# Sparse attention: scores between the halves of a chunk, compression's chunks last and gathered from the accumulator, its batches in pairs

## The chip, the cores and the metric

The kernel runs on one core of a Trainium2 chip. The metric is the device time of one execution in microseconds, as the median of several runs. The engines that matter are TensorE (PE, matmuls), VectorE (DVE), ScalarE (ACT), GpSimd (POOL) and SyncE (SP), which issues the weight loads. Each engine works through its own queue in order; they meet at semaphores, counters on which an instruction waits.

## What is computed

Two transformer-like blocks run one after the other on a sequence of 256 tokens with 1024 features, all in fp32. The change touches only the sparse attention of the second block. Cut to it, the reference is:

```python
k_c, v_c, k_s, v_s, k_w, v_w = split(rms_norm_2(h, kv_norm) @ kv_w, 6)          # 4 groups of 64 each
def compress(t, pe, w1, w2):                                                     # 15 windows of 32 tokens, step 16
    blocks = t[:, blk_idx] + pe[:, None, :]
    return silu(blocks.reshape(B, n_cmp, G, CMP_LEN * d) @ w1) @ w2
kc, vc = compress(k_c, cmp_pe_k, ...), compress(v_c, cmp_pe_v, ...)
proj = x @ w_in;  q = proj[..., :1024];  gate = sigmoid(proj[..., 1024:])        # 16 heads, 4 per group
p_c = masked_softmax(q @ kc + bias, dist_c >= 0);   o_c = p_c @ vc               # compressed
p_s = masked_softmax(q @ k_sel + bias, causal);     o_s = p_s @ v_sel            # selected blocks
p_w = masked_softmax(q @ kwin + bias, in_window);   o_w = p_w @ vwin             # window
o = gate0 * o_c + gate1 * o_s + gate2 * o_w
return o @ w_out
```

With 256 tokens there are 4 blocks of 64 to select from and up to 16 are taken, so all of them are, and the window of 512 covers the sequence: both of these branches are causal attention over all tokens, each with its own K and V.

## The kernel before

**Weights.** All weights pass as 190 chunks of 1 MB (128 partitions x 2048 numbers) through four `raw` slots that SP loads. Each fp32 product is made of three fast ones: ACT's `split_hi` (line 342) rounds a chunk to `wh`, DVE's `split_lo` (line 350) makes the rest `wl` = `raw` - `wh`, and PE multiplies `wh` with both parts of the activations and `wl` with the high part. `split_hi` of a chunk waits till PE is done with the chunk four earlier, whose slot it takes (`mm_done`), `split_lo` waits for `split_hi` (`hi_ready`), and PE for `split_lo` (`lo_ready`). In a layer's list `stage_hi(n)` and `stage_lo(n)` are these splits for the n-th chunk of the layer; chunks 14 on belong to the output product. A chunk's product (`product_t`, `product_n`; inner matmuls at lines 369 and 405 to 409) is 48 matmuls of 256 columns. Products land in two accumulators by turns, acc0 and acc1: `claim` waits until the one of two chunks ago was copied out (`acc_out`).

**The stage.** The 14 chunks of sparse attention are, in order, `kc`, `vc` (K and V that are compressed), `ks`, `q0`, `kw`, `vs`, `q1`, `vw`, `q2`, `ck0`, `ck1`, `cv0`, `cv1` (the weights of compression), `q3`. ACT copies a query chunk out of the accumulator (`q_take`), DVE the others: `t2_take` (K, V to compress, through a buffer `t2`, line 1465, and from there into the windows' high and low parts `rgh`, `rgl`, lines 1473 to 1481), `kv_take` (line 1487), `raw_take` (`ck`, `cv` results into `cmp_s`, line 1494).

**Batches.** Attention goes in twelve batches: s0 to s3 (selected), w0 to w3 (window), c0 to c3 (compressed), one per group of four heads. Of each, PE makes the scores (`scores_of`, line 1930), DVE adds the bias and finds the maxima (`scores_take`, line 1529, into `ns` and `negmax`), ACT makes eight exponentials (`exps_of`, line 993), DVE scales them to gated probabilities (`probs_take`, lines 1542 to 1554), PE transposes them (`probs_turn`, line 1959; three banks of four), ACT copies these out (`turned_out`, line 1008, into `npt`), and PE multiplies with V (`values_of`, line 1986). Scores and turns use four "work" banks of PSUM in rotation (`nsa_work_banks`): a score bank is free when the maxima are found (`n_max`), a turn's bank when ACT has copied it (`n_pt`).

**What sets the order.** There is no scheduler: the work of each engine is a list written by hand, and each queue runs as it is written. The lists of PE, DVE and ACT for this stage are what the change rewrites. In PE's list before, a batch's scores often stand right ahead of the turn of the batch before, and whole chunks lie between these pairs. Of POOL's list the bias copies, three clears and the loads count.

Of the kernel before, what the change touches and what calls it, by code (L numbers as in the profile page):

```python
# [24 lines left out]
P = 128  # L25
SEQ = 256
# [52 lines left out]
for _name, _n in PHASES:  # L79
# [4 lines left out]
NSA_CHUNKS = ("kc", "vc", "ks", "q0", "kw", "vs", "q1", "vw", "q2", "ck0", "ck1", "cv0", "cv1", "q3")  # L84
NSA_CHUNK = {n: START["nsa"] + i for i, n in enumerate(NSA_CHUNKS)}
NSA_GROUP = {n: GROUP["nsa"] + i for i, n in enumerate(("kc", "vc", "ks", "q0", "kw", "vs", "q1", "vw", "q2", "ck",
                                                        "cv", "q3"))}


NSA_BATCHES = ("s0", "w0", "s1", "w1", "s2", "w2", "s3", "c0", "w3", "c1", "c2", "c3")  # L90
NSA_NTH = {b: i for i, b in enumerate(NSA_BATCHES)}
NSA_BIG = [b for b in NSA_BATCHES if b[0] != "c"]
NSA_TURNS = {b: sum(3 if a[0] != "c" else 1 for a in NSA_BATCHES[:i]) for i, b in enumerate(NSA_BATCHES)}


NSA_STEPS = (("S", "s0"), ("T", "s0"), ("S", "w0"), ("S", "s1"), ("T", "w0"), ("S", "w1"), ("T", "s1"), ("S", "s2"),
# [3 lines left out]


def nsa_work_banks():

    uses, freed = {}, [("norm_lo", 36 + 2 * KT)] * 4
    n = 0
    for stage, b in NSA_STEPS:
        uses[stage, b] = []
        for j in range(3 if stage in "ST" and b[0] != "c" else 1):
            uses[stage, b].append((n % 4,) + freed[n % 4])
            freed[n % 4] = {"S": ("n_max", NSA_NTH.get(b, 0) + 1), "T": ("n_pt", NSA_TURNS.get(b, 0) + j + 1),  # L110
                            "PV": ("y_sum", int(b[1:] or 0) + 1), "turn": ("cmp_hid", 6), "w2": ("kct_out", 1)}[stage]
# [46 lines left out]
def build(nc, io):  # L158
    with ExitStack() as ctx:
# [7 lines left out]
        sb("pad_weights", [P, 480])  # L167
        raw = sb("raw", [P, SLOTS, CHUNK])
        wh = sb("wh", [P, SLOTS, CHUNK], F32R)
        wl = sb("wl", [P, SLOTS, CHUNK], F32R)  # L170
        x = sb("x", [P, TT, D])
        hx = sb("hx", [P, KT, 2, SEQ], F32R)
        hh, hl = hx[:, :, 0, :], hx[:, :, 1, :]
# [21 lines left out]
        sb("pad_arena", [P, 40])  # L195
# [8 lines left out]
        def arena_after(used, *tensors):  # L204
            with ExitStack() as scope:
# [26 lines left out]
        (ksw, vsw, nbias, cbias, nq, kcb, gate_n, gate_f, peb, hidk, pe_in) = arena(  # L232
            ("ksw", [P, 2, 2, SEQ], F32), ("vsw", [P, 2, TT, CW], F32), ("nbias", [P, 2, 4, SEQ], F32),
            ("cbias", [P, 4, TT, 4, N_CMP], F32), ("nq", [P, 4, 2, SEQ], F32), ("kcb", [P, 2, HD], F32),
            ("gate_n", [P, TT, 48], F32), ("gate_f", [48, SEQ], F32), ("peb", [P, 2, 2], F32), ("hidk", [P, 2, 60], F32),
            ("pe_in", [P, 2, 16, 2], F32))
        after_small, after_npt, after_kv = 29 * 1024, 47 * 1024, 63 * 1024
        ns, npt = arena_after(after_small, ("ns", [P, 2, 6 * CW], F32), ("npt", [P, 3, 512], F32))
        t2, w_gate, wgh, wgl = arena_after(after_small, ("t2", [P, GROUPS, SEQ], F32), ("w_gate", [P, KT, 48], F32),
                                           ("wgh", [P, KT, 48], F32R), ("wgl", [P, KT, 48], F32R))  # L240
        kvh, kvl, rgh, rgl = arena_after(after_npt, ("kvh", [P, KT, SEQ], F32R), ("kvl", [P, KT, SEQ], F32R),
                                         ("rgh", [P, 2, 16, 62], F32R), ("rgl", [P, 2, 16, 62], F32R))

        cp, vcb, he, ysum = arena_after(after_npt, ("cp", [P, 4, TT, 4, 32], F32), ("vcb", [P, 2, 2, P], F32),
                                        ("he", [P, 2, 2, 2, P], F32), ("ysum", [P, 2, 512], F32))
        cst, = arena_after(after_npt + 6 * 1024, ("cst", [P, 4, SEQ], F32))
        cmp_s, = arena_after(after_kv, ("cmp_s", [62, 2, CW], F32))
# [53 lines left out]
        cb_out, cleared = sem("cb_out"), sem("cleared")  # L301
# [69 lines left out]
        def product_t(pe, c, g, ah, al, ready=None):  # L371

            c, g = (c if isinstance(c, At) else At(c)), (g if isinstance(g, At) else At(g))
            take(pe, c)
            bank, s = claim(pe, g), c.mod(SLOTS)
            for sub in range(2):
# [8 lines left out]
            last.then_inc(mm_done, 1)  # L385

        def product_n(pe, c, g, ah, al, k0=0, nk=KT, total=KT, ready=None):
# [5 lines left out]
            take(pe, c)  # L393
            if k0 == 0:
                claim(pe, g)
            bank, s = acc[g.mod(2)], c.mod(SLOTS)
            for t in range(TT):
# [13 lines left out]
            last.then_inc(mm_done, 1)  # L411


        def product_w(pe, c, g, ah, al, k0, nk, total, ready=None, at=0, last=True):

            c, g = (c if isinstance(c, At) else At(c)), (g if isinstance(g, At) else At(g))
            take(pe, c)
            s = c.mod(SLOTS)
            for t in range(TT):
# [142 lines left out]
        def _(pool):  # L562
# [122 lines left out]
            pool.wait_ge(mm_done, NSA_CHUNK["vw"] + 1)  # L685
            g.memset(he[:], 0.0).then_inc(cleared, 1)
# [18 lines left out]
        def _(act):  # L705
# [1520 lines left out]
```

## Time and profile before

| what | value |
| --- | --- |
| median of 3 runs | 1329.99 us (1327.93 to 1332.57) |
| the profiled execution | 1336.07 us, span 1334.1 us |
| PE busy in the span | 1238.5 us (93%), 7404 matmuls |
| DVE, ACT, POOL busy | 780.7 (59%), 598.1 (45%), 168.7 us (13%) |
| sparse attention in the trace | 942.8 to 1103.6 us, PE busy 134.59 us of 160.80 |
| its output product | from 1103.56 us |

PE is busy for nearly all of the span. Its busy time counts matmuls whose ends are modelled, so what is read from the trace is where PE has nothing to do and what it waited for. The granted clock says at how much of its full rate, 2.4 GHz, the clock gate lets PE run in a stretch; 0.50 is the lower level, 1.2 GHz.

### The profile page before, as it was taken

How to read it: one execution, taken by the hardware profiler on the slowest of the kernel's cores; microseconds unless marked ns; L12 is line 12 of the kernel's file. 1: busy time of each engine (PE TensorE's matmuls, PEld its weight loads, DVE VectorE, ACT ScalarE, POOL GpSimd, SP SyncE). 2: the span in 40 equal slices, each digit the busy share in tenths (PEclk: the TensorE clock that was granted, in tenths of full speed). 3: DMA queues.
4: the chain of work that ended last, by engine and by line, in shares of the span. 5: the costliest groups of instructions: out<-in, count | busy, mean ns of one | idle time of the engine just before them, and what ended most of it. 6: DMA issues, size and time to landing. Idle time of an engine off the chain costs nothing.

```text
span 1334.1 us, 19058 instructions
## 1 busy us (share of the span) xinstructions
PE 1238.5 (93%) x7404; PEld 1093.9 (82%) x7404; DVE 780.7 (59%) x964; ACT 598.1 (45%) x827; POOL 168.7 (13%) x171
## 2 busy tenths in 40 slices
PE   6999999998899997999989799999798777999997
PEld 6899999997788886888868688877788656888876
DVE  5744754466788444454544677744865555777632
ACT  6635553443444334344344444443455544544430
POOL 1000000031233101211100222200101001122200
PEclk9989989998899998999999899999898889999999
DMA  9333433544355555444535455554343304455530
GB/s 352 118 143 127 163 130 135 189 158 161 127 186 187 214 198 178 158 155 161 184 132 189 141 190 189 189 189 164 127 158 127 127 1 158 138 182 186 189 124 32
DMA packets 32002, 212.00 MB, mean 159 GB/s; under 512 B 4197, under 2 KB 4861, under 8 KB 7624
## 3 DMA queue, kind: packets, MB, share of 16 engines
q1 hardware_dynamic: 28936, 201.68, 42.4%
q0 software_dynamic: 2720, 9.26, 2.0%
q8 instruction: 43, 0.70, 0.2%
q10 hardware_dynamic: 288, 0.23, 0.1%
q14 instruction: 15, 0.12, 0.0%
HBM read 210.08 MB, written 1.07 MB: 158 GB/s over the span
## 4 chain that ended last, share of the span: by engine, by line
PE 81%; issue 6%; DVE 6%; ACT 4%; DMA 1%; POOL 1%; SPq 0%; DVEq 0%; POOLq 0%; ACTq 0%
PE acc L369 43%; PE acc L448 17%; PE acc L450 8%; PE aux L369 6%; ACT wh L342 1%; PE acc L405 1%; PE acc L409 1%; PE acc L407 1%; DVE ns L1529 1%; DMA raw<-in_stream 1%; PE aux L502 1%; ACT ns L993 1%; PE aux L1959 1%; DVE wl L350 1%; DVE x L1419 1%
## 5 line engine op out<-in xcount | busy, mean ns | idle before, releaser
L342 ACT ACTIVATE wh<-raw 128x2048 fp32r<-128x2048 f32 x190 | 364.3, 1917 | 336.0 <-PE acc L369 208.7
L350 DVE TENSOR_TENSOR wl<-raw,wh 128x2048 fp32r<-128x2048 f32 x130 | 297.9, 2293 | 282.5 <-ACT wh L342 282.5
L448 PE MATMUL acc<-hx,wh 128*128 128x512 f32 x960 | 340.0, 400 | 0.8 <-DVE hx L1330 0.8
L450 PE MATMUL acc<-hx,wl 128*128 128x256 f32 x960 | 269.3, 281 | 0.0
L369 PE MATMUL acc<-hx,wh 128*128 128x256 f32 x1280 | 244.6, 293 | 4.4 <-issue 2.2
L448 PEld LDWEIGHTS acc<-hx,wh 128*128 128x128 f32 x960 | 181.6, 189 | 46.3 <-issue 1.9
L369 PEld LDWEIGHTS acc<-hx,wh 128*128 128x128 f32 x1280 | 209.8, 201 | 8.2 <-issue 5.6
L369 PE MATMUL acc<-hx,wl 128*128 128x256 f32 x640 | 186.2, 291 | 0.0
L450 PEld LDWEIGHTS acc<-hx,wl 128*128 128x128 f32 x960 | 182.3, 190 | 0.0
L357 DVE TENSOR_TENSOR wl<-raw,wh 128x1024 fp32r<-128x1024 f32 x120 | 154.0, 1283 | 35.3 <-ACT wh L342 35.3
L369 PEld LDWEIGHTS acc<-hx,wl 128*128 128x128 f32 x640 | 128.2, 200 | 0.0
L369 PE MATMUL acc<-wh,hx 128*128 128x512 f32 x320 | 105.1, 403 | 3.4 <-DVE gate L1304 3.4
L607 POOL TENSOR_TENSOR hid2l<-ft,hid2h 128x256 f32 (+1 forms) x44 | 62.6, 1422 | 201.9 <-ACT hid2h L931 201.9
L457 DVE TENSOR_REDUCE fpre<-acc 128x256 f32<-128x512 f32 x88 | 60.5, 688 | 29.1 <-PE acc L450 29.1
L369 PEld LDWEIGHTS acc<-wh,hx 128*128 128x128 f32 x320 | 61.4, 192 | 17.3 <-DVE gate L1304 3.6
L369 PE MATMUL acc<-wh,hid2h 128*128 128x512 f32 x176 | 70.2, 399 | 4.7 <-DVE mixed L1413 4.7
L369 PE MATMUL acc<-wl,hid2h 128*128 128x512 f32 x176 | 69.6, 395 | 0.0
L369 PE MATMUL acc<-wh,hid2l 128*128 128x512 f32 x176 | 69.4, 395 | 0.0
L369 PE MATMUL acc<-wl,hx 128*128 128x512 f32 x160 | 63.3, 396 | 0.0
L502 PE MATMUL aux<-ident,xn 128*128 128x128 f32 x96 | 21.2, 409 | 32.2 <-DVE xn L493 32.2
L369 PE MATMUL acc<-wh,hid1h 128*128 128x512 f32 x128 | 49.8, 389 | 0.0
L369 PE MATMUL acc<-wl,hid1h 128*128 128x512 f32 x128 | 49.8, 389 | 0.0
(303 smaller groups left out, 1789.6 us busy)
## 6 DMA issues: line engine op xcount, KB each, us to landing
raw<-in_stream SPq DMA_DIRECT2D x190, 1024.0 KB, 4.7
bias_b<-in_bias POOLq DMA_DIRECT2D x7, 512.0 KB, 3.7
grow<-in_grows POOLq DMA_DIRECT2D x4, 512.0 KB, 4.7
nbias<-strip POOLq DMA_DIRECT2D x4, 512.0 KB, 4.0
x<-in_x SPq DMA_DIRECT2D x2, 512.0 KB, 4.0
y<-x SPq DMA_DIRECT2D x1, 1024.0 KB, 4.0
decay<-in_decay POOLq DMA_DIRECT2D x1, 512.0 KB, 3.8
growb<-in_grows POOLq DMA_DIRECT2D x1, 512.0 KB, 3.6
```

The source lines that it names most:

```text
L342: nc.scalar.activation(wh[:, s, :], raw[:, s, :], ACT.Copy).then_inc(hi_ready, 1)
L350: nc.vector.tensor_tensor(wl[:, s, :], raw[:, s, :], wh[:, s, :].bitcast(F32), ALU.subtract).then_inc(lo_ready, 1)
L357: ins = nc.vector.tensor_tensor(wl[:, s, cols], raw[:, s, cols], wh[:, s, cols].bitcast(F32), ALU.subtract)
L369: return nc.tensor.matmul(*args, start=start, stop=stop)
L405: nc.tensor.matmul(out, ah[:, k, tok], wh[:, s, cols], start=(k == 0 and t == 0), stop=False, skip_group_check=True)
L407: nc.tensor.matmul(out, ah[:, k, tok], wl[:, s, cols], start=False, stop=False, skip_group_check=True)
L409: last = nc.tensor.matmul(out, al[:, k, tok], wh[:, s, cols], start=False, stop=(k == total - 1), skip_group_check=True)
L448: nc.tensor.matmul(out[:, :], wh[:, s, cols], hx[:, k].rearrange("p a n -> p (a n)"), start=(k == 0), stop=False, skip_group_check=True)
L450: last = nc.tensor.matmul(out[:, 0:SEQ], wl[:, s, cols], hh[:, k, :], start=False, stop=(k == KT - 1), skip_group_check=True)
L457: return nc.vector.tensor_reduce(dst, bank[:, :].rearrange("p (a n) -> p n a", a=2), AX_X, ALU.add).then_inc(acc_out[g.mod(2)], 1)
L502: tr = nc.tensor.transpose(aux[:, k // 2, c0:c0 + P], xn[:, t, k * P:(k + 1) * P], ident[:])
L607: g.tensor_tensor(dst_l, full_value, dst_h.bitcast(F32), ALU.subtract).then_inc(hid_lo, 1)
```

## The change

The chunks are taken in the order `ks`, `q0`, `q1`, `kw`, `vs`, `vw`, `q2`, `kc`, `q3`, `vc`, `ck0`, `ck1`, `cv0`, `cv1`. PE's products can be issued in halves (`subs`, `toks`), with other work between. The batches are s0, s1, w0, w1, s2, w2, s3, w3 and then the compressed ones in two pairs, cA (c0, c1) and cB (c2, c3). The windows are gathered by `windows_take` straight from the accumulator, with no `t2`; their later eight offsets are copied by POOL (`late_windows`). The steps of compression are made apart for K and V, and the tables of ACT are loaded accordingly. The small tensors are placed ahead of the large buffers in SBUF. The core of the diff:

```diff
-NSA_CHUNKS = ("kc", "vc", "ks", "q0", "kw", "vs", "q1", "vw", "q2", "ck0", "ck1", "cv0", "cv1", "q3")
+NSA_CHUNKS = ("ks", "q0", "q1", "kw", "vs", "vw", "q2", "kc", "q3", "vc", "ck0", "ck1", "cv0", "cv1")
-NSA_STEPS = (("S", "s0"), ("T", "s0"), ("S", "w0"), ("S", "s1"), ("T", "w0"), ("S", "w1"), ("T", "s1"), ("S", "s2"),
+NSA_STEPS = (("S", "s0"), ("S", "s1"), ("T", "s0"), ("S", "w0"), ("T", "s1"), ("S", "w1"), ("T", "w0"), ("T", "w1"),
...
-        sb("pad_weights", [P, 480])
-        raw = sb("raw", [P, SLOTS, CHUNK])
...
+        sb("pad_weights", [P, PAD])
+        raw = sb("raw", [P, SLOTS, CHUNK])
...
+            def late_windows(i):
+                pool.wait_ge(gath, 2 * i + 1)
+                g.tensor_copy(rgh[:, i, 8:16, 0:HD], rgh[:, i, 0:8, 1:HD + 1].bitcast(F32)).then_inc(shifted, 1)
+                pool.wait_ge(gath, 2 * i + 2)
+                g.tensor_copy(rgl[:, i, 8:16, 0:HD], rgl[:, i, 0:8, 1:HD + 1].bitcast(F32)).then_inc(shifted, 1)
...
-            def t2_take(i):
+            def windows_take(i):
...
+                def part(r, sh, half):
+                    return (r[HD * sh:HD * sh + HD, i, 0:8, 0:HD].rearrange("p j (s h n) -> p j s h n", s=2, h=2)[:, :, :, half, :],
+                            bank[HD * half:HD * half + HD, :].rearrange("p (s n j a) -> p a j s n", s=2, j=8, a=2)[:, sh])
+                for sh in range(2):
+                    for half in range(2):
+                        dst, src = part(rgh, sh, half)
+                        v.tensor_copy(dst, src)
+                v.tensor_copy(rgh[:, i, :, HD:HD + 2], pe_in[:, i]).then_inc(gath, 1)
+                dve.wait_ge(gath, 2 * i + 1)
+                for sh in range(2):
+                    for half in range(2):
+                        dst, src = part(rgl, sh, half)
+                        ins = v.tensor_tensor(dst, src, part(rgh, sh, half)[0].bitcast(F32), ALU.subtract)
                 ins.then_inc(acc_out[g % 2], 1)
...
+            stage_lo(7)
             kv_take("kw", ksw[:, 1])
+            probs_take("s1")
+            scores_take("w0")
             stage_lo(8)
             kv_take("vs", vsw[:, 0])
+            probs_take("w0")
+            scores_take("w1")
             stage_lo(9)
...
+            kv_take("vw", vsw[:, 1])
+            probs_take("w1")
             stage_lo(10)
...
+            scores_take("s2")
             stage_lo(11)
+            probs_take("s2")
+            scores_take("w2")
+            windows_take(0)
+            probs_take("w2")
             stage_lo(12)
...
+            scores_take("s3")
             stage_lo(13)
+            windows_take(1)
+            probs_take("s3")
+            scores_take("w3")
+            stage_lo(14)
             raw_take(0)
...
+            nsa_k("kw", 0)
+            scores_of("s1")
+            nsa_k("kw", 1)
             probs_turn("s0")
+            nsa_v("vs", 0)
             scores_of("w0")
+            nsa_v("vs", 1)
             values_of("s0")
+            probs_turn("s1")
+            nsa_v("vw", 0)
+            values_of("s1")
+            scores_of("w1")
+            nsa_v("vw", 1)
             probs_turn("w0")
+            nsa_q("q2", 0)
             values_of("w0")
+            nsa_q("q2", 1)
+            probs_turn("w1")
+            nsa_k("kc", 0)
+            values_of("w1")
             scores_of("s2")
+            nsa_k("kc", 1)
+            nsa_q("q3", 0)
             scores_of("w2")
+            nsa_q("q3", 1)
             probs_turn("s2")
+            nsa_k("vc", 0)
             values_of("s2")
+            scores_of("s3")
+            nsa_k("vc", 1)
             probs_turn("w2")
+            cmp_half(0, 0)
             values_of("w2")
             scores_of("w3")
+            cmp_half(0, 1)
             probs_turn("s3")
+            turn_cmp(0)
```

ACT's list after has, in the same stretch, `exps_of("s1")`, `stage_hi(7)`, `exps_of("w0")`, `stage_hi(8)`, the copies of turn s1, `exps_of("w1")`, `stage_hi(9)`, and later `exps_of("s2")`, `stage_hi(11)`, then `exps_of("w3")`, `stage_hi(14, 15)`. The rest of PE's list is the second half of compression, and the output product's first chunk, issued token half by token half with values c2 and c3 between.

Three places show the move in the queues; a row is a line, an operation and its tensors with the semaphores that it waits for. First DVE, around the copy of `kw`, before (`small` and `coef` belong to the probabilities of s0):

```order
L1542 TENSOR_SCALAR small<-rowsum 128x8 [waits n_exp,gate_ready]
L1543 RECIPROCAL small<-small 128x8 [waits dve_step]
L1545 TENSOR_TENSOR coef<-small,gate_n 128x8 [waits dve_step]
L1554 TENSOR_TENSOR ns<-ns,coef 128x512 [waits dve_step]
L1554 TENSOR_TENSOR ns<-ns,coef 128x1024
L1487 COPY ksw<-acc0 128x512 [waits mm_done]
L350 TENSOR_TENSOR wl<-raw,wh 128x2048 [waits hi_ready]
L1487 COPY vsw<-acc1 128x512 [waits mm_done]
```

and after (the probabilities are those of s1, the last row begins the maxima of w0):

```order
L363 TENSOR_TENSOR wl<-raw,wh 128x2048 [waits hi_ready]
L1526 COPY ksw<-acc1 128x512 [waits mm_done]
L1590 TENSOR_SCALAR small<-rowsum 128x8 [waits n_exp]
L1591 RECIPROCAL small<-small 128x8 [waits dve_step]
L1592 TENSOR_TENSOR coef<-small,gate_n 128x8 [waits dve_step]
L1600 TENSOR_TENSOR ns<-ns,coef 128x512 [waits dve_step]
L1600 TENSOR_TENSOR ns<-ns,coef 128x1024
L1571 ISA ns,negmax<-aux,nbias 128x128 [waits n_turn,nbias_in0,n_scores]
```

The copy of `kw` stood behind probabilities and ahead of a split, and now stands behind a split and ahead of probabilities.

Second ACT at the same place, before (the exponentials of w0, line 993, and the splits behind them, line 342):

```order
L993 ACTIVATE ns,rowsum<-ns,negmax 128x128 [waits n_max]
L993 ACTIVATE ns,rowsum<-ns,negmax 128x128 x3
L993 ACTIVATE ns,rowsum<-ns,negmax 128x256 x4
L976 ACTIVATE nq<-acc0 128x512 [waits mm_done]
L342 ACTIVATE wh<-raw 128x2048 [waits mm_done,full1]
L342 ACTIVATE wh<-raw 128x2048 [waits mm_done,full2]
```

and after, from the copies of turn s0 (line 1039) and the exponentials of s1 (line 1022) to the split with number 8:

```order
L1039 ACTIVATE npt<-aux 128x512 [waits n_turn] x3
L1022 ACTIVATE ns,rowsum<-ns,negmax 128x128 [waits n_max]
L1022 ACTIVATE ns,rowsum<-ns,negmax 128x128 x3
L1022 ACTIVATE ns,rowsum<-ns,negmax 128x256 x4
L355 ACTIVATE wh<-raw 128x2048 [waits mm_done,full2]
L1022 ACTIVATE ns,rowsum<-ns,negmax 128x128 [waits n_max]
L1022 ACTIVATE ns,rowsum<-ns,negmax 128x128 x3
L1022 ACTIVATE ns,rowsum<-ns,negmax 128x256 x4
L355 ACTIVATE wh<-raw 128x2048 [waits mm_done,full3]
```

Each split now stands alone behind the exponentials of one batch; before, two splits stood together.

Third PE, before: the scores of s1 and, right behind them, the turn of w0 (line 1959):

```order
L409 MATMUL acc<-wh,kvl 128x256
L1930 MATMUL aux<-ksw,nq 128x128 [waits n_max,acc_out0,n_pt]
L1930 MATMUL aux<-ksw,nq 128x256
L1930 MATMUL aux<-ksw,nq 128x128
L1930 MATMUL aux<-ksw,nq 128x256 x3
L1930 MATMUL aux<-ksw,nq 128x128 [waits n_half]
L1930 MATMUL aux<-ksw,nq 128x128
L1959 MATMUL aux<-ident,ns 128x128 [waits n_max,n_probs]
```

and after: the end of the first half of `vs`, the scores of w0, which wait for the copy of `kw` (`acc_out1`), and the second half:

```order
L426 MATMUL acc<-wh,kvl 128x256
L1994 MATMUL aux<-ksw,nq 128x128 [waits n_pt,n_max,acc_out1]
L1994 MATMUL aux<-ksw,nq 128x256
L1994 MATMUL aux<-ksw,nq 128x128
L1994 MATMUL aux<-ksw,nq 128x256 x3
L1994 MATMUL aux<-ksw,nq 128x128 [waits n_half]
L1994 MATMUL aux<-ksw,nq 128x128
L422 MATMUL acc<-wh,kvh 128x256
L424 MATMUL acc<-wl,kvh 128x256
L426 MATMUL acc<-wh,kvl 128x256
```

The turn no longer follows the scores; half a chunk does.

## Rows read from the trace of the kernel before

**Rows 1.** The page: shares of the chain that ended last, by engine

```profile
PE 81%; issue 6%; DVE 6%; ACT 4%; DMA 1%; POOL 1%; SPq 0%; DVEq 0%; POOLq 0%; ACTq 0%
```

**Rows 2.** Stretch: length, busy PE, PEld, DVE, ACT, POOL (instructions), PEclk, DMA, GB/s

```profile
942.80:1103.60 160.80, 134.59 (x1007) 122.17 (x1007) 102.12 (x272) 86.58 (x207) 5.58 (x13) 0.89 0.29 103
```

**Rows 3.** Waits of PE, 942.8 to 1103.6: total us, times, longest us

```profile
PE aux L1959 <- DVE negmax L1529: 14.5, 5, 3.8
...
PE aux L1930 <- ACT npt L1008: 2.5, 2, 1.9
PE acc L369 <- issue: 2.2, 1, 2.2
```

**Rows 4.** Timeline of PE: start us, us, engine, line, operation, count

```profile
976.89 0.28 PE L369 MATMUL acc<-kvl,wh 128*128 128x256 f32 x1
977.01 0.28 PE L369 MATMUL acc<-kvh,wl 128*128 128x256 f32 x1
...
1005.97 1.58 PE L1930 MATMUL aux<-ksw,nq 64*128 64x128 f32 x16
1007.48 0.66 PE L1959 MATMUL aux<-ident,ns 128*128 128x128 f32 x4
...
1027.82 0.41 PE L369 MATMUL acc<-wh,rgl 128*62 128x256 f32 x1
1028.03 0.41 PE L369 MATMUL acc<-wh,rgh 128*62 128x256 f32 x1
...
1049.19 1.52 PE L1986 MATMUL aux<-npt,vsw 128*64 128x256 f32 x12
```

**Rows 5.** Timeline of DVE around batch s0

```profile
974.77 0.28 DVE L1529 CUSTOM_DVE_ANT_0 ns<-aux,nbias 128x128 f32<-128x128 f32 x1
...
983.22 0.68 DVE L1487 COPY ksw<-acc 128x512 f32<-128x512 f32 x1
983.82 2.28 DVE L350 TENSOR_TENSOR wl<-raw,wh 128x2048 fp32r<-128x2048 f32 x1
```

**Rows 6.** Timeline of ACT: batch s0, and a split behind batch s2

```profile
977.11 0.40 ACT L993 ACTIVATE ns<-ns,negmax 128x128 f32<-128x128 f32 x1 [1.59 <-DVE negmax L1529]
...
980.64 1.91 ACT L342 ACTIVATE wh<-raw 128x2048 fp32r<-128x2048 f32 x1
...
1046.95 1.91 ACT L342 ACTIVATE wh<-raw 128x2048 fp32r<-128x2048 f32 x1
```

**Rows 7.** Timeline of DVE behind batch s2

```profile
1049.47 2.29 DVE L350 TENSOR_TENSOR wl<-raw,wh 128x2048 fp32r<-128x2048 f32 x1
1051.68 0.41 DVE L1494 COPY cmp_s<-acc 62x256 f32<-62x256 f32 x1
```

**Rows 8.** Groups, 942.8 to 1103.6: count, busy us, mean ns, idle before

```profile
L1480 DVE TENSOR_TENSOR rgl<-t,rgh 128x480 fp32r<-128x480 f32 x4 | 3.8, 998 | 0.1
L1465 DVE COPY t<-acc 64x512 f32<-64x512 f32 x4 | 2.7, 686 | 0.1
L1473 DVE CAST rgh<-t 128x480 fp32r<-128x480 f32 x4 | 2.2, 581 | 0.1
L1575 DVE COPY vcb<-aux 64x256 f32<-64x256 f32 x2 | 0.8, 422 | 0.0
...
L1008 ACT ACTIVATE npt<-aux 128x512 f32<-128x512 f32 x24 | 13.5, 595 | 27.4 <-PE aux L1959 27.4
L993 ACT ACT_TABLE_LOAD x2 | 2.6, 1283 | 0.0
...
L687 POOL MEMSET cp<- 128x1024 f32 x1 | 1.0, 952 | 0.0
```

**Rows 9.** Stretches as in rows 2, after long waits and near the end

```profile
1011.40:1018.30 6.90, 6.90 (x50) 6.77 (x48) 2.98 (x6) 4.26 (x18) 0.45 (x2) 0.84 0.43 157
1026.60:1034.30 7.70, 7.70 (x52) 7.51 (x50) 3.08 (x6) 6.16 (x19) 0.45 (x2) 0.73 0.23 87
1084.50:1091.20 6.70, 6.68 (x31) 4.84 (x31) 1.50 (x7) 5.15 (x20) 0.00 (x0) 0.50 0.00 0
```

More of the change, by code:

```diff
@@ L116 @@
 NSA_WORK = nsa_work_banks()
+PAD = 136
 NORMS = ["mix", "mlp", "ret", "ffn0", "nsa", "ffn1"]
@@ L1887, in turn_cmp, with nsa_t @@
-            def turn_cmp():
-                nsa_out_of(pe, "ck")
-                nsa_out_of(pe, "cv")
-                bank = nsa_bank(pe, "turn", "")
-                for j in range(2):
-                    for sub in range(2):
-                        tr = nc.tensor.transpose(bank[:, 128 * j + 64 * sub:128 * j + 64 * sub + 62],
-                                                 cmp_s[:, j, P * sub:P * (sub + 1)], ident[0:62, 0:62])
+            def nsa_t(name, ah, al, ready=None, subs=(0, 1)):
+                product_t(pe, NSA_CHUNK[name], NSA_GROUP[name], ah, al, ready, subs)
@@ new lines, in nsa_k, with nsa_q, nsa_v, cmp_half @@
+            def nsa_k(name, *subs):
+                nsa_t(name, kvh, kvl, None, subs)
+            def nsa_q(name, *subs):
+                nsa_t(name, hh, hl, None, subs)
+            def nsa_v(name, *toks):
+                product_n(pe, NSA_CHUNK[name], NSA_GROUP[name], kvh, kvl, toks=toks)
+            def cmp_half(i, ch):
+                name = ("ck", "cv")[i]
+                c = At(NSA_CHUNK[f"{name}{ch}"])
+                if ch == 0:
+                    pe.wait_ge(gath, 2 * i + 2)
+                    claim(pe, At(NSA_GROUP[name]))
+                else:
+                    pe.wait_ge(shifted, 2 * i + 2)
+                take(pe, c)
+                s = c.mod(SLOTS)
+                out = acc[NSA_GROUP[name] % 2][0:66, 0:CW]
+                for jj in range(8):
+                    j = 8 * ch + jj
+                    w = slice(jj * CW, (jj + 1) * CW)
+                    mm(out, rgh[:, i, j, :], wh[:, s, w], start=(j == 0))
+                    mm(out, rgh[:, i, j, :], wl[:, s, w])
+                    last = mm(out, rgl[:, i, j, :], wh[:, s, w], stop=(j == 15))
+                last.then_inc(mm_done, 1)
@@ L1896, in turn_cmp, with cmp_w2_k @@
+            def turn_cmp(j):
+                nsa_out_of(pe, ("ck", "cv")[j])
+                bank = nsa_bank(pe, "turn", "kv"[j])
+                for sub in range(2):
+                    tr = nc.tensor.transpose(bank[:, 80 * sub:80 * sub + 66], cmp_s[:, j, P * sub:P * (sub + 1)],
+                                             ident[0:66, 0:66])
                 tr.then_inc(cmp_turned, 1)
-            def cmp_w2():
-                pe.wait_ge(cmp_hid, 6)
-                bank = nsa_bank(pe, "w2", "")
+            def cmp_w2_k():
+                pe.wait_ge(cmp_hid, 2)
+                bank = nsa_bank(pe, "w2", "k")
@@ L1912, in scores_of @@
             def scores_of(b):
[L1914 to L1917 removed]
+                if b[0] == "c":
+                    bank, pair = nsa_bank(pe, "S", b), "AB".index(b[1])
                     pe.wait_ge(kct_out, 1)
                     for t in range(TT):
[L1920 to L1941 removed]
@@ L1942, in scores_of @@
-                last.then_inc(n_scores, 1)
+                        for i in range(2):
+                            for s in range(2):
+                                lo = t * CW + i * P + s * HD
+                                last = mm(bank[:, lo:lo + HD], nq[:, 2 * pair + i, s, t * P:(t + 1) * P], kcb[:, pair, :],
+                                          start=True, stop=True)
+                    last.then_inc(n_scores, 1)
+                    return
+                kind, i = "sw".index(b[0]), int(b[1])
@@ new lines, in scores_of, with part @@
+                nsa_out_of(pe, f"q{i}")
+                nsa_out_of(pe, ("ks", "kw")[kind])
+                banks = [nsa_bank(pe, "S", b, j) for j in range(3)]
+                def part(h, t, s):
+                    rows = slice(HD * h, HD * h + HD)
+                    out = (banks[1 + h][:, s * SEQ:(s + 1) * SEQ] if t else
+                           banks[0][:, (2 * s + h) * P:(2 * s + h + 1) * P])
+                    return nc.tensor.matmul(out, nq[rows, i, s, t * P:(t + 1) * P], ksw[rows, kind, i // 2, 0:P * (t + 1)],
+                                            start=True, stop=True)
@@ L2050, in _ @@
+            for i in range(1, 4):
+                out_product(i)
             norm_pe(pe, 5)
```

481 lines of the change are left out of this document (221 added, 260 removed), and 3 rows, old and new, of the table NSA_STEPS.

## The prediction

> **What bounds the kernel now.** I read the chain of waits first [rows 1]: four fifths of the chain that ends last is TensorE's (PE's) own work. So the kernel gets faster only where PE stands still or runs at the lower clock, and the next view is the stretch that the change rewrites, 942.8 to 1103.6 us, by busy time [rows 2]: 160.80 us long, PE busy 134.59, so 26.2 us of waiting, at a mean granted clock of 0.89. PE's waits there, by what released them, are the third view [rows 3]: 14.5 us in five waits of the turns (line 1959) for `negmax`, that is for a score bank that VectorE (DVE) has yet to empty, 2.5 us of scores (line 1930) for a bank that ScalarE (ACT) copies out, and 2.2 us without a releaser at a chunk's first product (the accumulator that `t2_take` still reads at 960.5). The change goes at the first and the last of these three: scores no longer stand right before the turn that needs their bank, and the take no longer goes through `t2`.
>
> **Prices of the new round.** PE: a chunk is 48 products 0.12 us apart, 5.8 us, so a half is 2.9; a batch's scores 1.5 us, a turn of 12 transposes (0.66 for 4) 1.5, the values 1.5 [rows 4]. DVE and ACT, from batch s0 at 974.8: the maxima start at 974.77 and ACT's exponentials at 977.11 (2.3 us), the eight exponentials end at 980.64 when ACT goes on (3.5), ACT's split of a chunk 1.9, DVE's split 2.3, the probabilities 2.6 with ACT's handoff (980.64 to 983.22; I take 2.4 where DVE goes on at once), a copy of K or V out of the accumulator 0.7 [rows 5, 6].
>
> **The change, part by part.**
> PE's work itself stays: the same 14 chunks, batches and turns; 66 rows instead of 62 are 4 more stationary columns in the 96 products of `ck` and `cv` whose 256 moving columns set the price, and the small batches' matmuls are the same ones in fewer groups. I put 0 there. What changes is the waiting, and with the new order it hangs on one thing: in DVE's queue the copies of `kw`, `vs`, `vw` and of `ck`'s result now stand behind `stage_lo` 7, 8, 9 and 14, each of which needs `stage_hi` of the same number, and that one stands in ACT's queue behind a batch's exponentials. Before, the copy of `kw` stands right behind probabilities, ahead of the split. The old trace shows such a queue once: ACT starts a split at 1046.95 [rows 6] as the exponentials of s2 end, DVE's split starts at 1049.47 and the copy of `cmp_s` only at 1051.68 [rows 7], 4.7 us after the exponentials. From scores to a copied tensor it is 1.5 + 2.3 + 3.5 + 1.9 + 2.3 + 0.7 = **12.2 us**, and PE comes to the copy's user sooner:
>
> 1. *Scores w0 need `kw`.* From the end of `kw`'s product: turn s0 1.5, ACT's last copy of it 0.6 [rows 8], exponentials s1 3.5, splits 1.9 and 2.3, copy 0.7: 10.5. PE meanwhile has turn s0 and half of `vs`, 4.4. Gap 6.1.
> 2. *Values s0 need `vs`.* 12.2 from w0's scores; PE has these and a half, 4.4. Gap 7.8.
> 3. *Values w0 need `vw`.* 12.2 from w1's scores; PE has scores, half, turn, half, 8.8. Gap 3.4.
> 4. *Turn s2, then `vc`.* From s2's scores: 1.5 + 2.3 + 3.5, splits number 11 1.9 + 2.3, probabilities 2.4; then the maxima of w2 2.3 and `windows_take(0)`, which holds the accumulator that `vc` claims: four copies of 256 elements and four subtracts, 0.42 each like the 64x256 copy, and a small cast of 0.2, 3.6 [rows 8]. Together 19.8. PE has scores, half, half, scores, half, turn: 13.2. Gaps of 6.6.
> 5. *From s3's scores to `turn_cmp(0)`.* 1.5 + 2.3 + 3.5, splits 13 1.9 + 2.3, `windows_take(1)` with its last subtract 3.9, probabilities s3 2.4, maxima w3 2.3, exponentials w3 3.5, splits 14 1.9 + 2.3, copy 0.4: 28.2. PE: scores, half, turn, half, values, scores, half, turn: 16.2. Gaps of 12.0 (ahead of values w2, turn s3 and above all `turn_cmp`).
> 6. *The tail.* Two rounds of the small chain (add, minimum, subtract, exponential, sum, multiply) instead of four, partly under values w3 and the first output product, but with four table loads of 1.28 us instead of two on ACT [rows 8]: I take 4 us, with bounds of 2 (less than two loads) and 7 (both rounds bare).
>
> The sum is 6.1 + 7.8 + 3.4 + 6.6 + 12.0 + 4 = 39.9 us of waiting, against the 26.2 that are there now: +13.7. **The clock.** After a long wait the granted clock is low: 0.84 over 1011.4 to 1018.3 and 0.73 over 1026.6 to 1034.3, and the thin stretch at 1084.5 runs at 0.50, the 1.2 GHz level [rows 9]; the products then stand 0.21 apart [rows 4]. Long waits are about as many as before, and behind a chain of fixed length a slower half (48 x 0.09 / 2 = 2.2 us more) is partly taken out of the next gap. So the waits are some 1.5 us shorter than the sum at full clock, and I add nothing else: **+12 us**. Bounds of this term: -3 (one more half swallowed) to +9 (the loss of 0.11 x 160.8 = 17.7 us growing with the waiting, by half).
>
> What is free: `late_windows` on GpSimd (POOL), four copies of 512 elements; the nearest row is a clear of 1024 elements at 0.95 us [rows 8], so at most 0.95 each and four of them 3.8, while the second half of `ck` comes after a half, values and scores (5.9); with that cover gone it would be 1 to 2 us. The chunk transfers stay ahead, since every split waits for PE's release, not for a load. The other memory layout moves every large buffer by whole KiB or half KiB; no row compares one tensor at two addresses, so I take 0; each ns on some 7400 matmuls would be 7.4 us.
>
> **A rule against the trace.** `windows_take` reads PSUM with a step of 64 bytes. No row of before does just that; a subtract of 480 elements with steps through SBUF takes 998 ns where a plain 512-element copy takes 686 [rows 8], so at this rate (2.1 ns an element) each of the eight is 0.53 instead of 0.42 and the take 0.9 longer. The Trainium skill, Advanced Engine Details and Errata, Memory Cachelines, states that PSUM has lines of 8 bytes, two fp32 values, and that patterns which are not contiguous slow matmuls down; if DVE paid likewise, every element would be a line of its own. That is a rival below.
>
> **The rivals.**
> *Takes at double price.* If a stepped read of PSUM costs twice, a take is 3.4 us longer; the first lies bare in gap 4, the second in gap 5, partly under PE's slower clock: +3.4 to +6.8, say +5. 1329.99 + 12 + 5 = 1347. For it: the stepped subtract's 998 ns. Against: the stepped cast is no dearer than a copy of the same size. The skill's line rule would give this time.
> *Faster.* The copies come in time. It decides at `kw`: if its copy ends within 4.4 us of `kw`'s product, half of `vs` covers it, and likewise the others. That takes exponentials and split out of the way (ACT idle early enough to have split 7 done before exponentials s1). Gaps 1 to 3 go (17.3) and some 7 of gap 5: 39.9 - 24.3 = 15.6, 10.6 less than now: 1319. Against it: split 7 overwrites the slot that `kw`'s product reads, so it can't start before that product's end, and even without exponentials 1.9 + 2.3 + 0.7 = 4.9 is past 4.4.
> *No change.* The layout or half of the gaps gives the 12 back (1.6 ns a matmul would): 1326 to 1334. Nothing in the rows speaks for it.
> *It doesn't do what it says.* The five waits for `negmax` stay where a turn's bank is that of scores just made (turn s2 behind scores w2). That is already in gap 4 and gives no other time.
>
> **How the numbers follow.** The profiled execution took 1336.07 us, its span 1334.1; the median of the runs is 1329.99, 6 lower. The sum is a difference in one stage, so I carry it over: 1348 in the profiled execution's terms, 1329.99 + 12 = **1342** as a median. Chances: forecast 0.63 (1337 to 1346), double price or a growing clock loss 0.17 (1346 to 1353), no change 0.09, faster 0.11. About 0.3%, 4 us, is what a measurement of this kernel can tell. So faster 0.11, same 0.09, slower 0.80. The range leaves out the faster case, part of no change and the dearest end: 1332 to 1351.
>
> **What would show it.** Right: PE waits of 5 to 8 us ahead of scores w0 and values s0, released by DVE's copies of `ksw` and `vsw`, each right behind a split; a wait of 6 or more ahead of the turn of `cmp_s`; waiting of 36 to 42 us in the stage. Gap 4 is wrong if `vc`'s first product starts without a wait after turn s2; the takes are wrong if one of their copies is far from 0.42 us. The forecast falls if the stage's waiting is under 30 us, if other stages change by over 2 us (the layout), or if a wait of over 3 us stands ahead of `cmp_half` (POOL).

## The result: slower by 0.7%, and the profile after

The changed kernel takes 1342.94 us (median of 5 runs, 1338.37 to 1348.05) against 1329.44 us (1326.32 to 1332.57) for the kernel before on the same chip: a ratio of 1.0073, 95% interval 1.0036 to 1.0109. Forecast were 1342 us and slower.

The profiled execution is the longest of the five: 1348.05 us with a span of 1345.9, 11.8 us more than the span of before. The view by stretches, for the stage from its first product to the end of its output product, shows where they lie. The row of before stands first, that of after second; columns as in [rows 2].

```profile
942.80:1125.74 182.94, 156.72 (x1102) 140.10 (x1102) 114.57 (x281) 96.77 (x218) 6.13 (x14) 0.91 0.31 110
```

```profile
945.35:1137.00 191.65, 153.77 (x1102) 135.89 (x1102) 107.79 (x263) 97.24 (x216) 8.58 (x18) 0.90 0.29 106
```

The stage is 8.7 us longer: PE waits 37.9 us in it instead of 26.2 (+11.7) and is busy 3.0 us less. The other 3 us of the span lie outside: the stage begins 2.55 us later, and 0.5 us come behind it. When the stage begins is chance, as the experiments show below.

PE's waits in the stage of after, in us in total, times, and the longest (the answer to [rows 3]):

```profile
PE aux L2054 <- issue: 7.5, 1, 7.5
PE aux L1947 <- DVE cmp_s L1533: 7.0, 1, 7.0
PE aux L1994 <- DVE ksw L1526: 6.2, 1, 6.2
PE aux L2054 <- DVE vsw L1526: 3.7, 1, 3.7
PE aux L2024 <- DVE negmax L1571: 3.1, 2, 1.6
PE acc L382 <- DVE ysl L1640: 2.3, 2, 2.0
PE acc L382 <- DVE rgl L1517: 2.2, 1, 2.2
PE aux L2054 <- ACT npt L1039: 2.1, 1, 2.1
PE aux L2024 <- DVE ns L1600: 2.1, 1, 2.1
```

The five waits of turns for maxima, 14.5 us in [rows 3], are down to 3.1. In their place stand four waits for copies out of the accumulator, 24.4 us together: scores w0 (line 1994), values s0 and w0 (line 2054) and the turn of ck's result (line 1947). The 7.5 us are listed under "issue"; DVE's timeline shows that they end with the copy of `vs`:

```profile
982.52 2.29 DVE L363 TENSOR_TENSOR wl<-raw,wh 128x2048 fp32r<-128x2048 f32 x1 [7.61 <-ACT wh L355]
984.73 0.68 DVE L1526 COPY ksw<-acc 128x512 f32<-128x512 f32 x1
...
996.28 2.29 DVE L363 TENSOR_TENSOR wl<-raw,wh 128x2048 fp32r<-128x2048 f32 x1 [5.48 <-ACT wh L355]
998.49 0.68 DVE L1526 COPY vsw<-acc 128x512 f32<-128x512 f32 x1
```

DVE stands still for 7.61 and 5.48 us at a split that waits for ACT's half of it, and the copy, whose product is long done, stands behind that split. PE goes on at 985.51 and 999.27, right behind the two copies:

```profile
985.51 2.93 PE L1994 MATMUL aux<-ksw,nq 64*128 64x128 f32 x16 [6.17 <-DVE ksw L1526]
...
999.27 2.83 PE L2054 MATMUL aux<-npt,vsw 128*64 128x256 f32 x12 [7.55 <-issue]
```

Both run at the lower clock: 2.93 us for scores that took 1.58 in [rows 4], 2.83 for values that took 1.52. The granted clock of just these two stretches, in the third column from the end, is 0.50:

```profile
985.51:988.44 2.93, 2.92 (x17) 2.60 (x17) 2.19 (x4) 0.00 (x0) 0.00 (x0) 0.50 0.77 260
999.27:1002.10 2.83, 2.83 (x13) 1.43 (x14) 2.20 (x4) 0.00 (x0) 0.00 (x0) 0.50 0.80 281
```

### The profile page after: what moved, and what is told of

It is laid out like the page before. It is cut to its first block, busy times and chain, and to the rows that moved or that the text cites. A ratio compares the mean times of both kernels' runs of the same rounds, so it can differ in the third digit from the quotient of the medians.

```text
span 1345.9 us, 19043 instructions
## 1 busy us (share of the span) xinstructions
PE 1236.2 (92%) x7404; PEld 1091.7 (81%) x7404; DVE 774.0 (58%) x946; ACT 598.6 (44%) x825; POOL 171.0 (13%) x175
## 4 chain that ended last, share of the span: by engine, by line
PE 80%; issue 6%; DVE 6%; ACT 5%; DMA 1%; POOL 1%; SPq 0%; DVEq 0%; POOLq 0%; ACTq 0%
PE acc L382 42%; PE acc L467 17%; PE acc L469 9%; PE aux L382 6%; ACT wh L355 1%; ACT ns L1022 1%; DVE wl L363 1%; PE aux L2054 1%; PE acc L422 1%; DMA raw<-in_stream 1%; PE acc L424 1%; PE acc L426 1%; DVE ns L1571 1%; PE aux L1994 1%; PE aux L521 1%
## 5 line engine op out<-in xcount | busy, mean ns | idle before, releaser
L382 PE MATMUL acc<-hx,wh 128*128 128x256 f32 x1280 | 239.8, 290 | 2.1 <-DVE hx L536 1.9
L467 PEld LDWEIGHTS acc<-hx,wh 128*128 128x128 f32 x960 | 181.7, 189 | 43.5 <-issue 1.9
L382 PEld LDWEIGHTS acc<-hx,wh 128*128 128x128 f32 x1280 | 205.4, 197 | 6.8 <-issue 4.0
L382 PE MATMUL acc<-wh,hid1l 128*128 128x512 f32 x128 | 49.9, 390 | 0.0
```

The costliest lines, as they stand in the source:

```text
L382: return nc.tensor.matmul(*args, start=start, stop=stop)
L467: nc.tensor.matmul(out[:, :], wh[:, s, cols], hx[:, k].rearrange("p a n -> p (a n)"), start=(k == 0), stop=False, skip_group_check=True)
```

## The experiments

**The theory** is one chain: exponentials, ACT's split, DVE's split, then the copy for which PE stands. **The rivals**: each wait is a price by itself; PE's new order (halves, turns behind) is what costs; the layout is dear.

**One swap, `kw`.** DVE copies `kw` ahead of split 7.

```diff
-            stage_lo(7)
             kv_take("kw", ksw[:, 1])
+            stage_lo(7)
```

> The changed kernel with one swap in VectorE's list: the copy of `kw` ahead of split 7 instead of behind it. Theory (one chain): the wait of 6.2 us ahead of scores w0 goes, but the copy of `vs` still stands behind split 8, and that behind the exponentials of w0, whose maxima can't begin before split 7 and the probabilities of s1 are done on VectorE. From the end of kw's product: turn s0 and its copies 2.1, exponentials s1 3.5, splits 1.9 and 2.3, probabilities 2.4, maxima 2.3, exponentials w0 3.5, splits 1.9 and 2.3, copy 0.7 = 22.9, against 8.8 of TensorE's work: a wait of about 14 us ahead of values s0 in the place of 7.5. Time within 3 us of the changed kernel, about 1341. Rival (each wait has a price of its own): the 6.2 us are simply saved and values s0 still waits 7.5: about 1337.

Measured: 1345.02 us, ratio to the kernel before 1.0072 (1.0039 to 1.0105); the stage 191.0 us. The stage, and its largest waits:

```profile
944.97:1136.01 191.04, 151.93 (x1102) 134.60 (x1102) 107.80 (x263) 97.39 (x216) 8.60 (x18) 0.90 0.30 106
```

```profile
PE aux L2054 <- issue: 14.0, 1, 14.0
PE aux L1947 <- DVE cmp_s L1533: 7.0, 1, 7.0
PE aux L2054 <- DVE vsw L1526: 3.7, 1, 3.7
```

The 6.2 us are gone from scores w0, and 6.5 more stand at values s0: 14.0 for 7.5. Next to nothing is gained (0.6 us of the stage), as the theory said; the rival with separate prices falls.

**One swap, `vs`.** The copy of `vs` ahead of split 8.

```diff
-            stage_lo(8)
             kv_take("vs", vsw[:, 0])
+            stage_lo(8)
```

> The changed kernel with one swap: the copy of `vs` ahead of split 8. Theory (one chain): the wait ahead of scores w0 stays at 6.2; from these scores the copy comes after 1.5 + 2.3 + 0.7 = 4.5 us, which TensorE's 4.4 us of scores and half a chunk cover, so the wait ahead of values s0 falls from 7.5 to about 1, and nothing grows: 7 to 9 us less than the changed kernel, about 1334. Rival (each wait has its price): 7.5 less as well, so only together with the swap of `kw` alone does this tell them apart. Rival (the exponentials are what is waited for, not the order of copy and split): the wait stays above 5 us, no gain.

Measured: 1336.31 us, ratio 1.0011 (0.9991 to 1.0031), the stage 182.5 us, 9.1 less than the changed kernel's. The wait at values s0 is down to 0.8, that at scores w0 as it was:

```profile
944.68:1127.21 182.53, 151.55 (x1102) 135.06 (x1102) 107.90 (x263) 97.10 (x216) 8.58 (x18) 0.92 0.31 111
```

```profile
PE aux L1994 <- DVE ksw L1526: 6.2, 1, 6.2
...
PE aux L2054 <- issue: 0.8, 1, 0.8
```

Of these 9.1 us, 6.9 are waiting and 2.2 PE's busy time. The same swap is worth 9 us at one link and next to nothing one link earlier. It is the order of copy and split that is waited for; the rival that blames the exponentials alone falls too.

**All four copies ahead of their splits** (`kw`, `vs`, `vw`, and ck's result ahead of split 14, each by the same swap).

> The changed kernel with four swaps in VectorE's list: the copies of `kw`, `vs`, `vw` and of ck's result each ahead of the split that stood in front. Theory (order of copy and split): of the waits of 6.2 + 7.5 + 3.7 + 7.0 us about 9 remain, as new ones behind splits and maxima (6 to 7 ahead of values s0, 2 to 3 ahead of values w0, some 5 ahead of values s3 in the place of turn_cmp's 7.0), the total of the stage falls by 12 to 14 us to the time of the kernel before or 2 us under it: 1327 to 1331. Rival (each wait has its price): all of the 24 us go, 1319. Rival (the new order of TensorE is what costs): less than 4 us gained, 1339 or more.

Measured: 1330.98 us, ratio 0.9948 (0.9920 to 0.9976), the stage 179.05 us, 12.6 less than the changed kernel's.

```profile
938.91:1117.96 179.05, 153.29 (x1102) 134.98 (x1102) 107.93 (x263) 97.02 (x216) 8.57 (x18) 0.91 0.32 113
```

```profile
PE aux L2054 <- ACT npt L1039: 8.9, 3, 4.6
PE aux L2054 <- issue: 6.2, 1, 6.2
PE aux L2024 <- DVE negmax L1571: 3.2, 2, 1.6
```

The chain comes back in part: 6.2 us at values s0, and values now wait for ACT's copies of the turns (8.9 us in three, where the changed kernel has 2.1 in one) instead of for K and V. With the four swaps PE's new order is no longer slower than the old one. It still waits 25.8 us (179.05 - 153.29), as long as the kernel before.

**The other two lists put in order.** PE's list stays as in the changed kernel; DVE's and ACT's for this stage are rewritten with the same steps. The core:

```diff
-            turned_out("s0")
             exps_of("s1")
+            turned_out("s0")
             stage_hi(7)
-            exps_of("w0")
             stage_hi(8)
             turned_out("s1")
+            exps_of("w0")
             exps_of("w1")
...
-            stage_lo(7)
             kv_take("kw", ksw[:, 1])
             probs_take("s1")
             scores_take("w0")
-            stage_lo(8)
             kv_take("vs", vsw[:, 0])
-            probs_take("w0")
+            stage_lo(7)
+            stage_lo(8)
             scores_take("w1")
-            stage_lo(9)
+            probs_take("w0")
             kv_take("vw", vsw[:, 1])
+            stage_lo(9)
...
             scores_take("s2")
-            stage_lo(11)
+            windows_take(0)
             probs_take("s2")
             scores_take("w2")
-            windows_take(0)
-            probs_take("w2")
+            stage_lo(11)
             stage_lo(12)
+            probs_take("w2")
```

> The changed kernel's list of TensorE unchanged; the lists of VectorE and ScalarE for this stage are put in another order (same steps): copies out of the accumulators come as soon as the product is done, maxima ahead of the probabilities of the batch before, the splits last of what is ready. Theory (TensorE's new order is good, and it is the other two lists that don't serve it): no wait in the stage is over 3 us, their sum is under 12, the granted clock of the stage rises from 0.90 to 0.95 or more, and the output product ends some 28 us earlier than in the kernel before: about 1302. Rival (TensorE's order itself costs, by halves and turns behind scores): waits of 25 us or more stay, 1325 or more. Rival (the low clock does not come from the waits): waits fall but the granted clock stays near 0.90, 1310.

Measured: 1299.94 us (4 runs, 1297.86 to 1305.87), ratio 0.9734 (0.9685 to 0.9783): 34 us less than the kernel before on that chip, the fastest version. The stage, and its longest waits:

```profile
938.19:1090.07 151.88, 142.32 (x1102) 127.43 (x1102) 107.72 (x263) 97.23 (x216) 11.85 (x18) 1.00 0.36 133
```

```profile
PE aux L2028 <- DVE ns L1602: 3.6, 2, 1.9
PE aux L2028 <- DVE negmax L1573: 1.3, 2, 1.0
```

No wait is over 1.9 us, their sum is 9.6, and the granted clock is 1.00 over the whole stage. The rivals that blame PE's order, or that part the clock from the waits, fall. Of the 31.1 us by which the stage is shorter than before, 16.7 are waiting (26.2 to 9.6) and 14.4 are PE's busy time (156.72 to 142.32) for the same 1102 matmuls, at a granted clock of 1.00 instead of 0.91: they go with the clock.

**The suspect put into the kernel before.** The copies of `kw`, `vs` and of ck's and cv's results, each behind the split that stood behind it, in the old order.

```diff
-            kv_take("kw", ksw[:, 1])
             stage_lo(8)
-            kv_take("vs", vsw[:, 0])
+            kv_take("kw", ksw[:, 1])
             stage_lo(9)
+            kv_take("vs", vsw[:, 0])
...
-            raw_take(0)
             stage_lo(14)
+            raw_take(0)
...
-            raw_take(1)
             stage_lo(16)
+            raw_take(1)
```

> The kernel before with the changed kernel's suspect put in: the copies of `kw`, `vs` and of ck's and cv's results each behind the split that stood behind them. Theory (a copy behind a split costs only what lies between the product's end and the copy's user on TensorE that is less than the chain): in the old order a whole chunk of 5.8 us and a turn lie between, scores w0 follow all of `vs`, values s0 all of `q1`, so nothing is added: within 0.3% of the kernel before. Rival (a copy behind a split is dear wherever it stands): four copies late by 2.3 us or more each, 8 us or more slower.

Measured: 1335.99 us against 1333.92, ratio 1.0017 (0.9982 to 1.0051): the same. PE's waits are those of [rows 3] again:

```profile
PE aux L1959 <- DVE negmax L1529: 14.4, 5, 3.8
...
PE aux L1930 <- ACT npt L1008: 2.5, 2, 1.9
PE acc L369 <- issue: 2.2, 1, 2.2
```

A copy behind a split costs nothing where a whole chunk and a turn lie before its user. It became dear only as the change brought the user to half a chunk. This profile also shows chance in the stage itself:

```profile
933.78:1112.77 178.99, 153.05 (x1102) 136.19 (x1102) 114.21 (x281) 96.58 (x218) 6.11 (x14) 0.92 0.31 113
```

The waiting, 25.9 us, is nearly the 26.2 of before, yet PE's busy time is 3.7 us less than there. Part of this arises ahead of the first altered step, which DVE reaches 39 us into the stage: from 16 to 24 us into it, around the same wait of 2.2 us ahead of `q0`'s first product, the granted clock is 0.79 in the profile of before (first row) and 1.00 here:

```profile
958.80:966.80 8.00, 5.78 (x37) 5.61 (x36) 7.86 (x12) 1.91 (x1) 0.00 (x0) 0.79 0.38 131
```

```profile
949.78:957.78 8.00, 5.76 (x48) 5.58 (x48) 7.86 (x12) 1.91 (x1) 0.00 (x0) 1.00 0.36 131
```

So the clock fell around this wait in one execution and not in the other. How much of the 3.7 us is chance and how much the altered list is not shown.

**The old order with refitted lists.** PE's list as in the kernel before, DVE's and ACT's put in a better order for it; the core:

```diff
             stage_lo(3)
             t2_take(0)
-            stage_lo(4)
             t2_take(1)
+            stage_lo(4)
...
+            scores_take("s2")
+            stage_lo(14)
             raw_take(0)
-            stage_lo(14)
-            scores_take("s2")
             probs_take("s2")
             stage_lo(15)
+            scores_take("w2")
             raw_take(1)
             stage_lo(16)
-            scores_take("w2")
...
-            turned_out("s3")
             exps_of("w3")
+            turned_out("s3")
```

> The kernel before with TensorE's list unchanged and the lists of VectorE and ScalarE put in a better order for it, as was done for the changed kernel (both takes through `t2` first, maxima ahead of the probabilities of the batch before, copies ahead of splits). It tells how much of the 34 us by which the refitted changed kernel is faster than the kernel before comes from the lists alone. Theory: both count; the waits of the turns behind their scores stay (about 2 us each, as TensorE makes scores right ahead of a turn whose bank they hold), the tail's go: 12 to 17 us less than the kernel before. Rival (lists alone): 28 or more less. Rival (TensorE's order alone): under 5 less.

Measured: 1309.46 us (4 runs, 1308.11 to 1311.98) against 1333.92, ratio 0.9833 (0.9769 to 0.9898). More than expected: 24 us, not 12 to 17. The turns' waits for maxima stay at about 2 us each, as foreseen (7.5 us in four, where before had 14.5 in five):

```profile
936.16:1099.23 163.07, 147.04 (x1102) 131.82 (x1102) 113.98 (x281) 96.42 (x218) 6.13 (x14) 0.97 0.35 124
```

```profile
PE aux L1967 <- DVE negmax L1536: 7.5, 4, 2.0
PE aux L1967 <- DVE ns L1561: 6.3, 2, 4.8
```

The stage is 19.9 us shorter than before. 10.2 of that is waiting (26.2 to 16.0), and 9.7 is busy time that came back with the clock (0.91 to 0.97), which the expectation had not counted. So the two lists alone carry 20 of the 31 us of the fastest version's stage, and PE's new order with its own lists the other 11. How good each pair of lists is for its order was not bounded, so the split is this one of these two versions. In both versions the median fell by 3 to 5 us more than the stage (34 for 31.1, 24 for 19.9); where that comes from is not shown.

**The layout alone.** The kernel before with the small tensors ahead of the large buffers:

```diff
-        sb("pad_weights", [P, 480])
-        raw = sb("raw", [P, SLOTS, CHUNK])
...
-        sb("pad_arena", [P, 40])
+        sb("pad_weights", [P, 136])
+        raw = sb("raw", [P, SLOTS, CHUNK])
```

> The kernel before with the memory layout of the changed one alone: the small tensors ahead of the large buffers, the pads as there. Theory: no product's spacing and no split's duration changes, the time is that of the kernel before within 0.3%, and the 2.5 us by which the changed kernel's profile enters the stage later are not the layout's. Rival (the layout is dear): 3 to 6 us slower, spread over all stages.

Measured: 1333.18 us against 1333.92, ratio 1.0007 (0.9973 to 1.0041): the same. The stage is that of before to 0.02 us:

```profile
937.31:1120.23 182.92, 156.71 (x1102) 140.10 (x1102) 114.55 (x281) 96.72 (x218) 6.12 (x14) 0.91 0.31 111
```

It begins 5.5 us earlier than in the profile of before, and with the changed kernel's code ahead of the stage it began between 938.2 and 948.0 in eight profiles. Where the stage begins is chance.

**ACT's splits ahead of the exponentials**, DVE's list as in the changed kernel:

```diff
-            exps_of("s1")
             stage_hi(7)
-            exps_of("w0")
+            exps_of("s1")
             stage_hi(8)
+            exps_of("w0")
...
-            exps_of("w1")
             stage_hi(9)
+            exps_of("w1")
```

> The changed kernel with ScalarE's list alone altered: splits 7, 8 and 9 each ahead of the exponentials that stood in front (of s1, w0, w1). Theory (the copy waits for the whole chain, exponentials included): the wait ahead of scores w0 falls from 6.2 to 2.1 + 1.9 + 2.3 + 0.7 - 4.4 = 2.6, that of values s0 from 7.5 to about 5, of values w0 from 3.7 to 3; 7 us less than the changed kernel, about level with e2 and the kernel before (1334). Rival (only VectorE's own order counts): no gain. Rival (the exponentials that now come later are dearer): slower than the changed kernel.

Measured: 1336.59 us against 1333.92, ratio 1.0041 (1.0008 to 1.0074); the stage 185.2 us, 6.4 less than the changed kernel's (7 expected).

```profile
PE aux L2054 <- issue: 5.0, 1, 5.0
...
PE aux L1994 <- DVE ksw L1526: 2.7, 1, 2.7
```

2.7 and 5.0 us as worked out (2.6 and 5): the exponentials are a link of the same chain. Values w0 wait 2.8 us (3 worked out), but now for ACT's copies of their turn.

**Filler in the waits, and the changed kernel once more beside it.** TensorE makes matmuls that nobody reads while it would stand still:

```diff
+            filler(40)
             scores_of("w0")
             nsa_v("vs", 1)
+            filler(48)
             values_of("s0")
```

> The changed kernel with matmuls that nobody reads put into TensorE's two longest early waits: 40 of 256 columns ahead of scores w0 and 48 ahead of values s0 (into a bank that is not yet in use), 4.8 and 5.8 us of the 6.2 and 7.5 that TensorE stands still there. The chains that end the waits are as they were. Theory (the low clock after a wait comes from standing still, and is a second price of the wait): the granted clock behind the waits rises from 0.73 and 0.71 to over 0.9, scores w0 take 1.6 us instead of 2.9 and values s0 1.5 instead of 2.8, each moves all that follows: the stage is 2.5 to 4 us shorter, 188 to 189. Rival (the clock follows something else, such as what the waiting engines do): clock and durations as before, the stage 191.6 or longer, as filler that overruns the wait delays.

> The changed kernel as it is, once more, beside the filler on the same chip: the stage 191.6 us long within 1 us, whatever the time at which the stage begins, which is chance (938 to 948 us in six profiles whose code up to there is the same). Rival: the length of the stage itself varies by 3 us or more from run to run, and then the differences of the other kernels in it mean little.

Measured: 1340.57 us with filler, ratio 1.0061 (1.0031 to 1.0091), and 1341.38 without, 1.0053 (1.0031 to 1.0075). By the runs alone the two can't be told apart; the profiles can. First the filler's PE timeline, then its stretches (the stage and behind the two waits), then the stretches of the changed kernel:

```profile
974.00 4.96 PE L382 MATMUL aux<-kvl,kvh 128*128 128x256 f32 x40
980.35 1.58 PE L1994 MATMUL aux<-ksw,nq 64*128 64x128 f32 x16 [1.39 <-DVE ksw L1526]
...
993.34 1.52 PE L2054 MATMUL aux<-npt,vsw 128*64 128x256 f32 x12 [2.58 <-issue]
```

```profile
940.19:1129.27 189.08, 161.12 (x1190) 144.28 (x1190) 107.71 (x263) 97.29 (x216) 8.61 (x18) 0.94 0.30 107
980.30:984.80 4.50, 4.45 (x40) 4.35 (x41) 4.40 (x21) 0.00 (x0) 0.00 (x0) 1.00 0.64 233
993.30:999.10 5.80, 5.76 (x48) 5.12 (x48) 2.21 (x5) 1.58 (x3) 0.00 (x0) 1.00 0.52 181
```

```profile
938.37:1129.97 191.60, 153.69 (x1102) 135.76 (x1102) 107.80 (x263) 97.23 (x216) 10.69 (x18) 0.90 0.30 106
978.50:984.70 6.20, 6.17 (x40) 5.66 (x40) 4.51 (x21) 0.85 (x5) 0.35 (x1) 0.73 0.47 169
992.20:998.00 5.80, 5.71 (x36) 4.34 (x37) 2.26 (x5) 1.58 (x3) 0.00 (x0) 0.72 0.53 181
```

The clock behind both waits is 1.00 instead of 0.73 and 0.72, the scores take 1.58 us instead of 2.93 and the values 1.52 instead of 2.83, and the stage is 2.5 us shorter with the chains unchanged. The lower clock is a second price of these waits: two steps at 0.50, 2.7 us together. And the changed kernel's stage repeats to 0.05 us (191.65 and 191.60), beginning at 945.35 in one and 938.37 in the other.

## Why the prediction was right, point by point

- *The chain from scores to a copied tensor.* Shown. Gap 1 was 6.17 us where 6.1 was worked out, gap 2 7.55 for 7.8, gap 3 3.67 for 3.4. The swap of `kw`, which only moves the wait, and the swap of `vs`, which takes 9 us off, show that it is a chain; the rows behind splits in the queue show its links.
- *Gap 4.* 2.10 us for probabilities s2, 1.57 for maxima and 2.24 at `vc`'s first product: 5.9 for 6.6. `vc` did wait for `windows_take(0)`.
- *Gap 5.* 2.13 ahead of values w2, 1.54 in turn s3 and 7.01 ahead of the turn of ck's result: 10.7 for 12.0. *The tail.* 3.9 us for 4.
- *The waiting in all.* 37.9 us for a sum of 39.9, of which the text took off 1.5.
- *Other stages.* The prediction named a change of over 2 us there as a sign against it. In the profiled execution the stage does begin 2.55 us later, but a second profile of the changed kernel begins it at 938.37 us, 4.4 us earlier than the profile of before. That is chance, and the layout alone changes nothing.
- *PE's busy time.* The prediction put PE's work at 0 and added nothing for the clock but 1.5 us of shorter waits. This was mis-sized: the same 1102 matmuls are busy for 3.0 us less, and this repeats (153.77 and 153.69 us in the two profiles of the changed kernel, 156.72 and 156.71 in those of before and of the layout alone). It is a balance: query chunks take 43.6 us for 47.4, but values 15.8 for 13.4 and scores 26.5 for 24.8. The largest gain among the batches is in the turns, 12.9 us for 16.7, which now have 5.2 us of waiting just before them instead of 19.7; the groups of the turns' line, before and then after:

```profile
L1959 PE MATMUL aux<-ident,ns 128*128 128x128 f32 x96 | 16.7, 326 | 19.7 <-DVE negmax L1529 14.5 <-DVE ns L1554 4.4 <-DVE cp L1514 0.8
```

```profile
L2024 PE MATMUL aux<-ident,ns 128*128 128x128 f32 x96 | 12.9, 283 | 5.2 <-DVE negmax L1571 3.1 <-DVE ns L1600 2.1
```

- *The time itself.* The stage grew by 8.7 us, not 12: the mechanism and the sign are shown, and the 3 us in which the forecast was too high are mainly the term above. That the median came out at the forecast's 1342 all the same is in part luck: in these runs the two medians lie 13.5 us apart, in another set the same two kernels stand at a ratio of 1.0053, 7 us.
- *Takes at double price.* Fell. The eight copies and subtracts of a take that read PSUM in steps of 64 bytes took 0.42 us each, as the plain 64x256 copy in [rows 8]:

```profile
L1517 DVE TENSOR_TENSOR rgl<-acc,rgh 64x256 fp32r<-64x256 f32 x8 | 3.4, 422 | 0.1
L1511 DVE CAST rgh<-acc 64x256 fp32r<-64x256 f32 x8 | 3.4, 420 | 0.1
```

  The rule on lines of PSUM in the Trainium skill (Advanced Engine Details and Errata, Memory Cachelines), stated there for matmuls, does not carry over to VectorE's reads in this kernel; the measurement decides.
- *POOL's copies and the layout.* Right: 0.61 us for each copy of `late_windows`, none of which PE waited for, and a layout that changes nothing.

## What to carry to other kernels

When work is brought closer to the step that needs it, count for each copy out of an accumulator what stands ahead of it in its engine's queue, and behind what that stands in the next queue, against the work left between product and user; a place that cost nothing at a distance of a chunk cost 6 to 8 us at half a chunk. Removing one link of such a chain may only move the wait, so the swap to try is the whole round. And where one engine's order is changed, the orders of the engines that feed it have to be refitted with it: the same list for TensorE was 0.7% slower or 2.7% faster than the kernel before, by the other two lists alone.

## What was not expected of the hardware

Waiting can cost twice, once as waiting and once in the clock behind it: in the fastest version 16.7 us less waiting went with 14.4 us less busy time, and in the old order with refitted lists 10.2 with 9.7. The filler shows the cause directly: TensorE that does useless work through a wait runs the next step in 1.58 us instead of 2.93. So the 156.72 us that TensorE was busy in the stage before held some 14 us that were lost to the lower clock, which a busy share of 86% (156.72 of 182.94) does not show.

There is no fixed rate, though. The changed kernel waits 11.7 us longer than the kernel before and is busy 3.0 us less. The filler cuts the two waits by 9.8 us (6.18 and 7.58 to 1.39 and 2.58) and the stage by only 2.5. In the versions without filler that wait 25.8 to 39.1 us, the busy time lies between 151.6 and 156.7 us and does not follow the waiting; it is clearly lower only in the two versions that wait least: 147.0 us at 16.0 and 142.3 at 9.6.
